# Differential attention: combining two softmaxes inside the transposing products

**Trace summary.** The page is one execution under the profiler, slowest core; times in us unless marked ns, Lnnn a source line. Parts: engine busy times, 40 slices in busy tenths (PEclk is TensorE's granted clock), DMA queues, the critical chain, the costliest instruction groups (busy, mean ns, idle before and its releaser), DMA issues. The chain is left out here.

```text
span 2310.6 us, 29963 instructions
## 1 busy us (share of the span) xinstructions
PE 2081.1 (90%) x9770; PEld 1269.6 (55%) x9770; DVE 1030.0 (45%) x2468; ACT 712.5 (31%) x1694; POOL 429.8 (19%) x443
## 2 busy tenths in 40 slices
PE   6999899999788886888869999999999998998997
PEld 4554466655677775556633444554564445764343
DVE  1001000083465663899812221106799976662122
ACT  3121000031334342766610011105233346652110
POOL 1000000000333330211111113005166640002211
PEclk9999999999899997899979999999999999998999
DMA  8010112010000002110063466302400013005854
GB/s 281 19 59 35 59 37 73 6 48 1 5 10 5 10 6 84 58 57 19 1 202 119 122 188 219 114 10 71 165 1 28 28 35 107 20 10 168 282 167 163
DMA packets 126735, 178.57 MB, mean 77 GB/s; under 512 B 23688, under 2 KB 95688, under 8 KB 125168
## 3 DMA queue, kind: packets, MB, share of 16 engines
q1 hardware_dynamic: 96344, 130.15, 17.2%
q0 software_dynamic: 11024, 25.89, 3.5%
q10 hardware_dynamic: 19216, 20.69, 3.0%
HBM read 147.15 MB, written 29.61 MB: 76 GB/s over the span
## 5 line engine op out<-in xcount | busy, mean ns | idle before, releaser
L215 PE MATMUL banks<-fr_w,actT 128*128 128x512 f32 (+1 forms) x640 | 225.2, 513 | 1.4 <-DMA fr_w<-w_in_e_dram 1.4
L215 PEld LDWEIGHTS banks<-fr_w,actT 128*128 128x128 f32 x640 | 122.9, 193 | 102.6 <-issue 93.1
L3887 DVE TENSOR_SCALAR_CACHE_REDUCE ch_hits<-c_chosen,ch_cand 128x384 bf16<-128x384 f32 (+1 forms) x186 | 175.9, 946 | 6.6
L596 PE MATMUL banks<-actT 128*128 128x350 f32 (+1 forms) x576 | 171.9, 462 | 6.3 <-ACTq L606 6.3
L2668 PE MATMUL banks<-a_weights,actT 128*128 128x512 f32 x384 | 175.5, 606 | 0.0
L3794 POOL TENSOR_SCALAR ch_hits_last<-c_chosen_last,ch_cand 40x832 f32<-40x832 f32 x62 | 146.1, 2365 | 136.5 <-DVE ch_cand L3897 94.2
L3814 PE MATMUL banks<-ptg_w,actT 128*128 128x512 f32 x384 | 165.0, 592 | 0.0
L596 PEld LDWEIGHTS banks<-actT 128*128 128x128 f32 x576 | 110.7, 192 | 67.1 <-ACTq L606 6.4
L2668 PEld LDWEIGHTS banks<-a_weights,actT 128*128 128x128 f32 x384 | 71.2, 192 | 96.6 <-issue 96.2
L2018 ACT ACTIVATE aa_prob<-aa_prob,aa_mx 128x128 f32<-128x128 f32 (+7 forms) x128 | 98.1, 767 | 83.6 <-DVE aa_mx L2116 68.8
L3814 PEld LDWEIGHTS banks<-ptg_w,actT 128*128 128x128 f32 x384 | 73.0, 190 | 91.6 <-issue 91.1
(11 more groups left out here) (568 smaller groups left out, 3638.3 us busy)
## 6 DMA issues: line engine op xcount, KB each, us to landing
tok_rows<-fr_stage SPq DMA_DIRECT2D x8, 1028.0 KB, 3.9
fr_w<-w_in_e_dram SPq DMA_DIRECT2D x8, 1024.0 KB, 22.1
a_pages<-cache_a_k_dram SPq DMA_DIRECT2D x58, 128.0 KB, 2.9
c_pages<-cache_c_k_dram SPq DMA_DIRECT2D x54, 128.0 KB, 4.0
c_pages<-cache_c_k_dram POOLq DMA_DIRECT2D x49, 128.0 KB, 4.5
actT<-w_in_e_dram SPq DMA_DIRECT2D x6, 1024.0 KB, 5.5
a_weights<-w_out_e_dram SPq DMA_DIRECT2D x3, 2048.0 KB, 13.0
a_pages<-cache_a_v_dram SPq DMA_DIRECT2D x48, 128.0 KB, 3.3
```

Of the source, the lines that this page charges most:

```text
L215: last = nc.tensor.matmul(m.ps[:, j, 0:w_j.shape[-1]], m.actT[:, c, t * P:t * P + P], w_j[:, c, :], start=(c == 0), stop=(c == KC - 1))
L596: last = nc.tensor.matmul(m.ps[:, NS * j + k, 0:tn], wring[:, s, c, j * P:(j + 1) * P], m.actT[:, c, t0:t0 + tn], start=(c == 0), stop=(c ...
L3887: tile_steps.after(V.tensor_scalar(hits[0:r, 0:x.shape[-1]], x[0:r], cand[0:r, j:j + 1].bitcast(F32), None, ALU.is_ge, ALU.add, accum_out= ...
```

**Timings so far.**

- median of 3 runs: 2317.82 us (2317.35 to 2318.07)
- profiled execution: 2312.29 us, span 2310.6 us
- busy over the span: TensorE 2081.1 us (90%), VectorE 1030.0 us (45%), ScalarE 712.5 us (31%)
- the stage of the change: 918 to 1150 us of the span

**Reference program.**

```python
def _diff_attn(q, k, v, pos_q, pos_k, lam, table):
    tq, tk = pos_q.shape[0], pos_k.shape[0]
    s = jnp.einsum('bqhgcd,bkhcd->bhgcqk', q, k).astype(jnp.float32) * A_DH ** -0.5
    ...
    p = jax.nn.softmax(jnp.where(mask, s + bias, -jnp.inf), axis=-1)
    a = p[:, :, :, 0] - lam * p[:, :, :, 1]
    o = jnp.einsum('bhgqk,bkhe->bqhge', a.astype(v.dtype), v)
    return o.reshape(o.shape[0], tq, A_HEADS, A_DV)
```

**Patch.**

`mix` is gone. VectorE scales the identity by the ratio of each query into a 128x128 diagonal, and TensorE makes each transposed block as the sum of two accumulated products: the first softmax times the identity and the second times the diagonal. Since `prob` is now read by TensorE, the next reader of scores into the same buffer waits for those products (`turned`) and no more for the combination.

```diff
-        mix = sb("mix", [P, 2, L]) if diff else None
+        diag = sb("diag", [P, 2, P]) if diff else None
...
                         for b in range(b0, b0 + bn):
-                            last = nc.tensor.transpose(m.ps[:, turn_bank(n, k), (b - b0) * P:(b - b0 + 1) * P],
-                                                       src[:, b * P:b * P + P], m.ident[:])
+                            at, cols = (b - b0) * P, slice(b * P, b * P + P)
+                            dst = m.ps[:, turn_bank(n, k), at:at + P]
+                            if diff:
+                                nc.tensor.matmul(dst, prob[:, n % 2, 0, cols], m.ident[:], start=True, stop=False)
+                                last = nc.tensor.matmul(dst, prob[:, n % 2, 1, cols], diag[:, n % 2, :], start=False,
+                                                        stop=True)
+                            else:
+                                last = nc.tensor.transpose(dst, prob[:, n % 2, 0, cols], m.ident[:])
                         last.then_inc(s["turned"], 1)
...
-                    if n >= 2 and diff:
-                        dve.wait_ge(s["combined"], n - 1)
-                    elif n >= 2:
+                    if n >= 2:
                         dve.wait_ge(s["turned"], groups_before[n - 1])
...
                     if n >= 2:
                         dve.wait_ge(s["turned"], groups_before[n - 1])
-                    nc.vector.scalar_tensor_tensor(out=mix[0:p.R, n % 2, 0:p.W], in0=prob[0:p.R, n % 2, 1, 0:p.W],
-                                                   scalar=r, in1=prob[0:p.R, n % 2, 0, 0:p.W], op0=ALU.mult,
-                                                   op1=ALU.add).then_inc(s["combined"], 1)
+                    nc.vector.tensor_scalar(diag[:, n % 2, :], m.ident[:], r, None, ALU.mult)\
+                        .then_inc(s["combined"], 1)
```

More of the change, by code:

```diff
@@ L1965, in turn @@
                     p, h = heads[n]
-                    src = mix[:, n % 2] if diff else prob[:, n % 2, 0]
                     pe.wait_ge(s["combined"] if diff else s["exp_half"], n + 1)
```

**Predicted.** TensorE and VectorE were taken as nearly full in layer 0's prompt attention; TensorE's work counted 310 us, the new wait's loop up to 340. Likeliest stage 325 us, 93 more than now: 2410 us, between 2388 and 2432.

**Effect.** The kernel now needs 5.8% more time.

The changed kernel takes 2452.52 us (median of 4 runs, 2448.08 to 2456.27) against 2317.95 us before: a ratio of 1.0578 with a 95% interval of 1.0559 to 1.0597. It is slower, as forecast, but by 134.6 us where 92 were forecast, and above the range.

A forecast was written before the change was run, and what follows sets the result against it.

The forecast's parts named there:

- What bounds the stage: Layer 0's prompt attention: VectorE busy 210.9 and TensorE 201.3 of 232.0 us, both close to full, neither taking much more for nothing.
- The price of a block: TensorE, layer 0's prompt attention: two plain products, 0.494 us, replace one transpose, 0.136 us; 103 us more over 288 blocks.
- The relief of VectorE: VectorE, per wide head: the 1.15 us mix gives way to a 0.2 to 0.3 us scaling, freeing about 0.9 us.
- The loop: Softmax buffer: products 3.46, reading 2.7, half a head's scores 1.0 and hand-overs, about 7.4 us a head; stage up to 340.
- The choice of the likeliest value: Layer 0's prompt attention: likeliest stage 325 us, 93 more than now, with 310 counted for TensorE and up to 340 summed.
- The way to the other side: Diagonal products at the transposes' 0.136 us: TensorE gains 39 us, VectorE loses some 40, kernel near 2305; chance of faster 0.03.

**Why the direction was right and the size too small.**

**The main cause.** The change costs 134.6 us, for two reasons. First, TensorE has to make two plain f32 products where it made one transpose: with that alone, mix and waits as before, the kernel takes 2378.57 us, 60 us more. Second, the combining products read `prob` themselves, so VectorE may not write the next scores but one into it before they end; with a third buffer of `prob`, which takes this wait away, the changed kernel falls from 2452.52 to 2376.66 us, by 76 us. The wait costs 47 us even with the cheap transposes (2365.41 us in place of 2318.75). The two costs taken alone, 60 and 47 us, make 107: the other 28 us come only when both are there, because the long products are a link of the loop that the wait closes.

**What bounds the stage: right.** The prediction read that TensorE and VectorE were both nearly full in the stage of the change and that TensorE's new work couldn't hide. With the wait removed by the third buffer TensorE is busy for 294.7 of the stage's 303 us.

**The price of a block: nearly right.** The prediction took 0.136 us for a transpose and 0.247 for a plain product from the time shown for a run of seven, which includes the end of the last one. From start to start it is 0.113 us for a transpose (seven of them from 1079.80 to 1080.59 us, before) and 0.228 for a product (sixteen from 1227.17 to 1230.82, after). So a block went from 0.113 to 0.456 us, 99 us more over 288 blocks where 103 were counted. TensorE's whole work was counted at 0.994 us a block, and a head of eight blocks takes 7.47 us when nothing waits, 0.934 a block: the stage without the wait was counted at 310 us and lasts 303.

The Trainium skill says in "Perfetto Trace Analysis", section "Transposes", that a transpose should be a transpose and not a standard product, since a transpose skips the arithmetic. The trace agrees on the order of the two, 0.113 us against 0.228 for 128x128 f32; it doesn't show the reason. The Trainium skill also says, in "TensorE: Matmul & The Clock Gate", section "Terms", that the transpose mode is 4 times faster for f32, without saying than what. Against a plain product the factor from start to start is 2.0 here, and the measurement decides.

**The relief of VectorE: right in size, worth nothing.** The mix of a head 896 wide took 1.15 us, and the diagonal, estimated at 0.2 to 0.3, takes 0.287. VectorE's busy time in the stage fell from 212 to 172 us. With TensorE full, the stage lasts as long with the mix and the two products (301 us) as with the diagonal and a third buffer (303 us).

**The loop: seen, but with a link missing.** This is the step that failed. The prediction saw that VectorE's reading of the scores into `prob` would follow the combining products, and closed the loop with half a head's scores, 1.0 us: products, reading, half the scores, about 7.4 us for a head 896 wide and up to 340 us for the stage. It overlooked that ScalarE does its work in a fixed order. In a head wider than 512, the products of head k-1 need a bank of PSUM, the memory that TensorE writes, and ScalarE's copy of head k-2's blocks frees it; this copy stands behind the exponentials of head k, which the new wait has made late. In a head 1,024 wide that link is 2.28 us of exponentials and 0.47 of a copy, in place of 1.0 us of scores, and the head takes 9.39 us where it took 4.6 to 4.8 before. A head 896 wide takes 8.47 us where 7.4 were counted. With the copy put ahead of the exponentials the loop is the one that the prediction described: a head 896 wide takes 7.21 us, the stage 338 us and the kernel 2407.48 us, 45 us less (some 40 at an equal granted clock). So the missing link is about as large as the 42 us by which the forecast of 2410 was missed. That the kernel with the exchanged order comes out next to 2410 is in part luck, as the next paragraph shows. In heads up to 512 wide the prediction names no link at all. There the products wait 14.2 us for the diagonal, which VectorE makes behind the late reading; the third buffer takes 16 us off these heads and the exchanged order nothing. No run tested that link by itself.

**The choice of the likeliest value: too low by its own account.** Between the 310 us of TensorE's work and the 340 of the loop the prediction took 325. The loop was the longer of the two, so by the prediction's own account the stage should have lasted up to 340, and with the loop that it described it lasts 338 (the sum over the tiles that gives 340 is not written out there). With 340 it would have said 2425. A second slip raised the forecast by 11 us: the 93 us were counted from a stretch of 232 us that cuts off both ends of the stage, which lasted 243 from its first score product to its last scaled output. Counted from 243, a stage of 325 us means 2400 and one of 340 means 2415. All of these are under the 2452 measured, so the missing link weighs more than the choice.

**The way to the other side** was that products with a diagonal might be as quick as transposes, and the kernel end near 2305 us. They take twice as long, and there are two of them for a block.

The Trainium skill says in "Perfetto Trace Analysis", section "Optimization Strategy", that a gap which repeats on the engine that should be full can mean too few buffers. The trace agrees: TensorE stood idle for 1.43 us ahead of the products of a head 1,024 wide, and with a third buffer it is busy for 97% of the stage.

**What to carry to other kernels.**

When a change moves the reading of a buffer from one engine to a later one, ask who writes that buffer next, and follow the new wait all the way round: through every engine whose instructions stand in a fixed order behind it, until it comes back to its start. The sum of that loop, not the busiest engine's work, is the time of a turn if it is the longer of the two; one more buffer can break it (76 us here), and a different order of two steps on an engine that isn't full can shorten it (45 us here). And a saving on one engine that is paid with more work on another, nearly full one may be lost from the start: here 40 us of VectorE's time were bought with 99 us of TensorE's.

**What had not been expected of the hardware and of the schedule.**

ScalarE was busy for 165 of the stage's 380 us, the least of the three large engines, and yet exchanging two of its steps was worth 45 us. In the trace of the changed kernel it shows only as TensorE waiting 35.9 us for a copy, while VectorE waits 163.4 us for TensorE's products and ScalarE 197.8 us for VectorE. Here, then, the length of a wait didn't tell what its place in the loop was worth.
